# Moving the preparation of small vectors one weight group later, and an inverse-root matmul one unit earlier

**Profile.** One profiled execution on the slowest core, in us unless ns is written; L12 is line 12 of the kernel. 1 busy time (PEld: TensorE's weight loads), 2 busy tenths in 40 slices (PEclk: granted clock), 3 DMA queues, 4 the chain that ended last, 5 costly groups with the idle time before them and its releaser, 6 DMA issues.

```text
span 2975.4 us, 44945 instructions
## 1 busy us (share of the span) xinstructions
PE 2904.2 (98%) x16464; PEld 2521.9 (85%) x16464; DVE 2130.5 (72%) x2390; ACT 1365.4 (46%) x1640; POOL 428.0 (14%) x400
## 2 busy tenths in 40 slices
PE   7999999999999999999999999999999997999998
PEld 6888888888888888888888888888888786888887
DVE  5766667876676677666666667876887777788766
ACT  5545444346644445443343344544434544444453
POOL 1000000203010000000000000015941100890110
PEclk9999999999999999999999999999999998999999
DMA  6454555653355665656565565556554454555454
GB/s 198 155 160 151 169 179 189 204 187 111 124 182 187 187 199 192 203 185 191 175 186 183 190 192 184 184 187 190 164 184 153 156 174 136 172 170 185 140 170 170
DMA packets 510288, 520.50 MB, mean 175 GB/s; under 512 B 17720, under 2 KB 500139, under 8 KB 509896
## 3 DMA queue, kind: packets, MB, share of 16 engines
q1 hardware_dynamic: 505248, 509.68, 54.6%
q0 software_dynamic: 4080, 6.30, 0.8%
q10 hardware_dynamic: 824, 2.69, 0.2%
HBM read 516.49 MB, written 2.12 MB: 174 GB/s over the span
## 4 chain that ended last, share of the span: by engine, by line
PE 58%; DVE 9%; ACT 3%; issue 2%; DVEq 0%; POOL 0%; ACTq 0%; POOLq 0%
PE PG L1929 36%; PE PG L1932 18%; DVE WL L1161 3%; ACT WH L641 1%; DVE G L1174 1%; PE PG L1963 1%; PE PG L1962 1%; PE PG L1961 1%; DVE MIX L1631 1%; DVE MIX L1518 0%; DVE F L1174 0%; DVE TT L1343 0%; ACT YH L738 0%; PE PX L2023 0%; DVE TT L1347 0%
## 5 line engine op out<-in xcount | busy, mean ns | idle before, releaser
L1929 PE MATMUL PG<-XH,WH 128*128 128x512 f32 x4864 | 1552.4, 401 | 32.2 <-DVE WL L1161 18.0
L1161 DVE TENSOR_TENSOR WL<-RAW,WH 128x1024 fp32r<-128x1024 f32 (+1 forms) x948 | 1136.4, 1232 | 453.8 <-ACT WH L641 443.3
L641 ACT ACTIVATE WH<-RAW 128x1024 fp32r<-128x1024 f32 (+1 forms) x972 | 993.5, 1050 | 762.9 <-PE PG L1932 521.7
L1932 PEld LDWEIGHTS PG<-XH,WL 128*128 128x128 f32 x4864 | 919.0, 189 | 217.9
L1932 PE MATMUL PG<-XH,WL 128*128 128x256 f32 x4864 | 959.9, 279 | 0.0
L1929 PE MATMUL PG<-YH,WH 128*128 128x512 f32 x2592 | 818.6, 397 | 5.1 <-DVE WL L1161 3.2
L1929 PEld LDWEIGHTS PG<-XH,WH 128*128 128x128 f32 x4864 | 748.1, 190 | 48.3 <-issue 36.2
L1932 PEld LDWEIGHTS PG<-YH,WL 128*128 128x128 f32 x2592 | 487.7, 188 | 115.4
L1932 PE MATMUL PG<-YH,WL 128*128 128x256 f32 x2592 | 509.8, 278 | 0.0
L1929 PEld LDWEIGHTS PG<-YH,WH 128*128 128x128 f32 x2592 | 395.6, 189 | 9.0 <-issue 7.5
L1174 DVE TENSOR_REDUCE G<-PG 128x512 f32<-128x1024 f32 x190 | 231.5, 1218 | 29.8 <-PE PG L1932 29.7
(11 more groups left out here) (296 smaller groups left out, 1668.7 us busy)
## 6 DMA issues: line engine op xcount, KB each, us to landing
RAW<-in_w_in_dram SPq DMA_DIRECT2D x488, 512.0 KB, 4.8
RAW<-in_w_ffn_gu_dram SPq DMA_DIRECT2D x176, 512.0 KB, 4.6
RAW<-in_w_ffn_down_dram SPq DMA_DIRECT2D x88, 512.0 KB, 4.7
RAW<-in_w_out_dram SPq DMA_DIRECT2D x64, 512.0 KB, 4.7
RAW<-in_w_rnn_out_dram SPq DMA_DIRECT2D x40, 512.0 KB, 4.6
RAW<-in_w_attn_out_dram SPq DMA_DIRECT2D x32, 512.0 KB, 4.6
RAW<-in_w_o_dram SPq DMA_DIRECT2D x32, 512.0 KB, 4.7
RAW<-in_w_ple_gate_dram SPq DMA_DIRECT2D x32, 512.0 KB, 4.8
```

The costliest lines, as they stand in the source:

```text
L641: nc.scalar.activation(WH[:, u % SLOTS, 0:nk, :], RAW[:, u % SLOTS, 0:nk, :], ACT.Copy)\
L1161: V_.tensor_tensor(WL[:, u % SLOTS, 0:nk, :], RAW[:, u % SLOTS, 0:nk, :], WH[:, u % SLOTS, 0:nk, :].bitcast(fp), ALU.subtract).then_inc(s. ...
L1929: mm(PG[:, 2 * par + j, :], WH[:, slot, kk, P * j:P * j + P], x, start=grp.opens and n == 0 and kk == 0, stop=False)
L1932: last = mm(PG[:, 2 * par + j, T:2 * T], WL[:, slot, kk, P * j:P * j + P], x[:, 0:T], start=False, stop=grp.closes and n == len(units) - 1 ...
```

**Starting point.**

- median of 3 runs: 2975.82 us (2975.24 to 2976.13)
- profiled execution, own time: 2977.33 us
- its span: 2975.4 us
- PE busy: 2904.2 us (98%)
- DVE busy: 2130.5 us (72%)
- ACT busy: 1365.4 us (46%)
- one high part on ACT, L641, mean: 1050 ns
- one low part on DVE, L1161, mean: 1232 ns
- mean granted PE clock: 0.991

**Task.**

```python
def rmsnorm(x, g):
    x32 = x.astype(jnp.float32)
    r = x32 * lax.rsqrt(jnp.mean(x32 * x32, axis=-1, keepdims=True) + EPS)
    return (r * g.astype(jnp.float32)).astype(x.dtype)

    h = rmsnorm(x, g_mix[i])
    proj = h @ w_in[i]
    x_r, g_r, q, k, v, gate_r, gate_a = jnp.split(proj, IN_SPLIT_POINTS, axis=-1)
    ...
    q = head_rmsnorm(q..., q_gain[i])
    k = head_rmsnorm(k..., k_gain[i])
```

**Patch.**

`derive` on ACT and DVE moves from behind the evacuation of the first group (ahead of the third group's splits) to behind the splits of the third group, ahead of the work on k. `rows_of_inverse` on PE moves from behind unit index 2 to behind unit index 1 of the second group. Nothing is added or left out.

```diff
--- before.py
+++ after.py
@@ -1094,14 +1094,14 @@
                 }.get(name) or post(name[:-1])
 
             between = {"tables": tables, "ln0": lambda: ln(0)}
-            pending, later, ahead = [], [derive], [0]
+            pending, first_group, ahead = [], True, [0]
             for ph in phases:
                 if ph.name in between:
                     pending.append(between[ph.name])
                     continue
                 fn, J = post(ph.name), len(ph.body)
                 for j, grp in enumerate(ph.body):
-                    if later:
+                    if first_group:
                         for h in range(DC // UK):
                             first_high(h)
                             split(grp, slice(h, h + 1))
@@ -1121,8 +1121,8 @@
                         job()
                     if split_late(ph, j) is not None:
                         split(grp, slice(split_late(ph, j), None))
-                    pending = [lambda fn=fn, j=j: fn(0, j)] + later
-                    later = []
+                    pending = ([derive] if first_turn(ph, j) else []) + [lambda fn=fn, j=j: fn(0, j)]
+                    first_group = False
 
                 def turn(i):
                     for j, grp in enumerate(ph.body):
@@ -1890,8 +1890,12 @@
                         job()
                     if split_late(ph, j) is not None:
                         split(grp, slice(split_late(ph, j), None))
-                    pending = ([first_diagonal, first_rows] if later else []) + [lambda fn=fn, grp=grp, j=j: fn(grp, 0, j)] + later
-                    later = []
+                    pending = [lambda fn=fn, grp=grp, j=j: fn(grp, 0, j)]
+                    if first_group:
+                        pending = [first_diagonal, first_rows] + pending
+                    elif first_turn(ph, j):
+                        pending = [derive] + pending
+                    first_group = False
 
                 def turn(i):
                     for j, grp in enumerate(B):
@@ -2262,7 +2266,7 @@
                         if first and j == 0 and ph.name == "attn":
                             mid = {0: last_transposes}
                         elif first and first_turn(ph, j):
-                            mid = {2: rows_of_inverse}
+                            mid = {1: rows_of_inverse}
                         elif first and j == 2 and ph.name == "attn":
                             mid = {0: lambda: sum_squares(1)}
                         if ph.name[:3] == "out" and int(ph.name[4]) in TOKEN_MAJOR:
```

**Forecast.** The prediction took TensorE to bound the kernel. Its entry into the fourth group moves from 61.5 to 55.5 us, a gain of 6.0 us, less 0.4 for the restart, which gives 2970.2 us, range 2969.0 to 2972.8.

**Effect.** The kernel needs nearly the same time, 0.21% less.

The changed kernel takes 2969.98 us (median of 20 runs, 2968.91 to 2972.24) against 2976.58 us for the kernel before (20 runs, 2975.24 to 2978.12). The ratio is 0.9979 with a 95% interval of 0.9972 to 0.9986, so 6.6 us (0.22%) faster, with 4.2 to 8.3 us inside the interval. The span of the profiled execution is 2968.4 us, before 2975.4.

A forecast was written before the change was run, and what follows sets the result against it.

The forecast's parts named there:

- PE starves once here: Ahead of the third group: TensorE is out of weights from 40.2 to 47.0 us, until VectorE makes the first low part.
- The spreading moves 2.8 us earlier: Second group: the inverse root is spread one unit earlier, at 34.0 instead of 36.8 us.
- the first wait falls to about 0.2 us: Ahead of the third group: first low part done at 40.3 us, so TensorE's wait of 6.8 us shrinks to about 0.2.
- a second wait of 2.2 us: Ahead of the fourth group: small vectors (5.4 us) delay k, so TensorE waits from 53.3 to 55.5 us.
- The restart costs 0.4 us: Allowance for TensorE's restart: 0.4 us taken off the gain of 6.0 us.
- 61.5 - 55.5 = 6.0: TensorE's entry into the fourth group: about 61.5 us before, 55.5 with the change, a gain of 6.0 us.
- A wait of some 2 us stays short of the fall: New wait ahead of the fourth group: 2.2 us should not drop the clock; otherwise up to 1.6 us are lost.
- Slower, 2987 us: Clock falls in the new wait, stays low through the fourth and half the fifth group: some 17 us lost; chance 0.04.
- most likely inside 0.2% of before: Whole kernel: gain just inside the 0.2% bound (5.95 us); chances 0.61 no change, 0.35 faster, 0.04 slower.

**Why the change made the kernel faster, and where the prediction was right and wrong.**

The main cause: before the change TensorE (PE) stood still for 6.80 us ahead of the third weight group, from 40.2 to 47.0 us, because VectorE (DVE) first had to copy the spread inverse root, evacuate q and prepare the small vectors before it could make the group's first low part. The clock fell during that wait to its lower level (0.50 of full, 1.2 GHz) and the group's first unit took 4.42 us instead of 2.87. With the preparation behind the third group's splits and the inverse root spread one unit sooner, the wait is 0.24 us and the granted clock stays at 1.00. DVE then pays for the preparation later, and PE waits 1.55 us ahead of the fourth group. From the second group's start to the first attention scores the stretch shrinks from 44.31 to 37.98 us, 6.33 us; the whole kernel went from 2976.58 to 2969.98 us.

Each part was run alone. With only the small vectors moved the stretch shrank by 3.55 us (time 4.3 us less), with only the spreading moved by 2.88 (2.9 less). With the small vectors moved and the spreading put at the end of the second group instead, only 0.42 us of the stretch was gained. With the small vectors split, so that only what k needs stands ahead of it, the second wait vanished and the stretch shrank by 8.13 us (9.4 less).

Point by point:

- *PE starves once here, on the first low part of the third group, and DVE's q and small vectors hold it.* Right: moving the small vectors alone took the wait from 6.80 to 3.01 us.
- *The spreading moves 2.8 us earlier and the first wait falls to about 0.2 us.* Right: 0.24. The earlier spreading is on the path although DVE stood idle for 5.0 us ahead of its copy: the idle time was the wait for that very product. With the small vectors moved and the spreading left where it was, the first wait was 2.77 us longer (3.01).
- *The small vectors delay k and open a second wait of 2.2 us.* The mechanism is right and the size was off: 1.55 us. The prediction charged the preparation with the 5.4 us it took before; behind the splits it takes 4.9 (43.19 to 48.10). Most of the difference is at the hand-over to ScalarE (ACT): before, its first scaled vector came 0.42 us after DVE's copy (40.78 to 41.20), now 0.03 us after it (44.00 to 44.03). The traces don't say why: ACT had finished the square of q at 40.66, before the copy ended, so it wasn't held by that instruction; it had been idle for 0.54 us when it began, where now it has been for 2.65. With only the spreading moved, the preparation stands where it stood before, and it again took 5.4 us with the same gap of 0.4. A further 0.2 us came from the third group, which ended a little later than the sum had it.
- *The restart costs 0.4 us, taken off a gain of 61.5 - 55.5 = 6.0.* Counted from the end of the second sum of squares it cost 0.23 beside the wait. The 61.5 for PE's entry into the fourth group before the change was an estimate: the trace has its first matmuls at 61.10, still overlapping that sum of squares. From the start of the second group that is 32.76 us, and 26.76 after the change, so the entry came 6.00 us earlier, as the sum had it; behind it the group ran 0.33 us shorter (11.55 to the scores, then 11.22), where the prediction took 0.4 off.
- *A wait of some 2 us stays short of the fall, since the old clock fell 3.6 us into its wait.* It came out so, but the reason doesn't hold, so this is in part luck. In the changed kernel the clock stayed at 1.00 here. It did so too through the wait of 3.01 us with the small vectors moved alone; with the spreading moved alone (wait of 4.01 us) it read 0.87 over 42 to 44 us and 0.50 behind it. But at about 2390 us, in code that the change doesn't touch, PE waits 1.85 us in every kernel's trace, and behind that wait the clock fell to 0.50 before and after the change and stayed at 1.00 with the small vectors split (rows below). The length of a wait alone doesn't decide it. The Trainium skill, "TensorE: Matmul & The Clock Gate", part 1, "The HAM clock gate", has the array's clock halved from 2.4 to 1.2 GHz when the engine has been idle and given back when it is busy. The traces agree in kind: 0.50 right behind the long waits, 1.00 again some microseconds of matmuls later. The prediction put the old fall some 3.6 us into the wait; its row of 0.90 over 42 to 44 us gives 3.4 (the clock down for the last 0.4 us of that stretch, the wait begun at 40.2), which changes nothing here.
- *Slower, 2987 us, if the clock stayed low for a group and a half.* It didn't happen; even behind the wait of 6.80 us before, the clock was back within the third group's first two units (1.00 over 51 to 52 us).
- *2970.2 us, and most likely inside 0.2% of before.* The time was 0.2 us off, and part of that is luck: the sum started from 2975.82 us, the median of three runs, where twenty give 2976.58, and it took off 5.6 us where 6.6 came; the two nearly cancel. That the change would most likely stay inside 0.2% the runs don't decide: the gain is 0.22% at the median where 0.19% was forecast, and the interval of 0.14 to 0.28% holds both. The step that failed is the size of the second wait with its restart, 2.6 us in the sum and 1.8 measured.

The two single gains add up to 6.43 us of that stretch and the full change gives 6.33, but they are not two independent parts. In these traces, one for each kernel, the clock's 1.55 us belong to the small vectors alone: with their move the clock holds through the wait that is left (3.01 us), while the earlier spreading alone leaves 4.01 us, in which it falls. And the second wait appears only where the small vectors stand behind the third group. Once it is there, DVE's chain sets the start of the fourth group: with the spreading two units later than in the change the first wait was 5.80 us and the clock fell, yet the stretch was 5.9 us longer than with the full change and not 7.7 (5.56 of wait and 2.14 of slow matmuls), since the slow third group filled the second wait.

**What to carry to other kernels.**

A block of small serial steps that two engines pass back and forth should be split by who needs each result first: here one scaled vector was needed at once and the rest was not, which let the work on k begin at 44.06 instead of 48.14 us, and splitting them took away the wait that moving the whole block had left. An idle time on a helper engine is no slack if it waits for the bounding engine's own product: follow the chain from the end of the wait back to its head, and place the head early. When a wait of TensorE is priced, add what the clock costs after it (1.5 to 2.1 us in the first unit here), and look whether a later wait takes that cost back; a short wait is no proof that the clock will hold.

**What the runs showed of the hardware.**

- The smallest steps are priced by their number more than by their size: on DVE 0.18 us for 22 columns and 0.15 for one, where a product of 512 columns takes 0.69. The page "VectorE: DVE Perf Modes" of the Trainium skill, section "The TRN2 errata", says that operations with an SBUF source pay a fixed extra latency for each instruction. These rows agree in kind; they don't separate that latency from the rest of an instruction.
- A short wait of PE costs slightly more than its idle time even at full clock: 0.23 us behind the wait of 1.55 us, and the same behind the one of 1.56 with the small vectors moved alone.
- A wait in which the clock falls costs more behind it: the unit of 2.87 us then took 4.33 us behind 4.01 us of wait, 5.01 behind 5.80 and 4.42 behind 6.80, so 1.5 to 2.1 us more, and not in the order of the waits.
- The same wait at the same place can be followed by a fall of the clock or not. At about 2390 us PE waits 1.85 us for DVE in code that no change here touches; over 2380 to 2400 us the granted clock was 0.91 before, after and with only the spreading moved, and 1.00 in the other three. The full change:

```profile
2384.22 0.70 PE L1933 MATMUL PG<-YH,WH 128*128 128x512 f32 x2 [1.85 <-DVE YH L1189]
2380.00:2400.00 20.00, 18.15 (x96) 15.64 (x95) 13.48 (x14) 7.80 (x9) 0.00 (x0) 0.91 0.43 137
```

The split kernel:

```profile
2382.06 0.70 PE L1941 MATMUL PG<-YH,WH 128*128 128x512 f32 x2 [1.84 <-DVE YH L1193]
2380.00:2400.00 20.00, 18.16 (x104) 15.71 (x104) 13.66 (x14) 8.71 (x9) 0.00 (x0) 1.00 0.50 157
```

Each kernel has one trace, so what decides it stays open. Matched matmul by matmul, the split kernel is 9.1 us ahead of the kernel before at 2355 us and 10.6 at 2523, so about 1.5 us hang on this one fall. So spans can differ by more than a change at the start has made (7.0 us here, where 6.33 lie in the stretch of the change and 0.43 ahead of it), and effects of one or two microseconds are better read in their own stretch.
